# Modulation vectors as finished columns, gates spread by transfers, and other branch ends in a float32 transformer of three layers

## The diff under test

The modulation weights are stored transposed, with inputs along the free dimension, and silu(c) is laid out as one row on all partitions. One VectorE operation with an accumulated sum makes 128 outputs of a modulation vector, as a finished column; the first vector alone is still made by TensorE as a row. Accumulators and TensorE's sums are gone. Gates are written as columns to a buffer in device memory and read back as a row on all partitions. At a branch end x isn't normalised: a diagonal matrix of the reciprocals (128x128) is the moving operand of the eight matmuls that turn it. VectorE takes blocks 0 and 1 in place of 6 and 7, the first two output blocks of a product are computed together block by block of the input, and more `keep_busy` matmuls stand between the tiles. Some weight subtractions change engine or place, and the order of the chunks follows.

```diff
+BY_DVE = [FIRST_CHUNK[name] + i for name, first, n in [("qk1", 0, 2), ("wq", 0, 1), ("wq", 3, 16), ("v", HIGHS, NKEYS + 1), ("out2", 0, HIGHS),
+                                                    ("mlp2", 0, 1), ("mlp2", 3, 64 + 1), ("mlp3", 0, 1), ("mlp3", 3, 64)]
+          for i in range(first, n)]
...
+BLOCK_ORDER = [0, 2, 1, 3, 4, 5, 6, 7]
+DVE_BLOCKS = [0, 1]
+ACT_BLOCKS = [b for b in range(DB) if b not in DVE_BLOCKS]
...
+GATES_DONE = [1, 2, 4, 4, 6, 6]
+A_GATE_ROWS = {0: A_ACC + D, 2: A_XN, 3: A_XN + 2 * D, 4: A_Y2, 5: A_Y2 + D}
...
+            def store_gate(n):
+                column = mod[:, AT[2], :] if n == 0 else mod[:, AT[5], :] if n == 1 else gate[:, n - 2, :]
+                sp.dma_start(gate_store.ap()[n].rearrange("(b p) -> p b", p=P), column, allow_slow_non_contiguous=True)\
+                    .then_inc(S["gate_stored"], 16)
+
+            def load_gate(n):
+                sp.wait_ge(S["gate_stored"], 16 * GATES_DONE[n])
+                sp.dma_start(gate_rows(n), gate_store.ap()[n:n + 1].to_broadcast([P, D])).then_inc(S["gate_rows_ready"], 16)
...
+            def first_pair(c, o, norm):
+
+                ws = [arrived_split(c + i) for i in range(2)]
+                pe.wait_ge(S["out_taken"], o)
+                outs = [out_home(o + i) for i in range(2)]
+                for i, k in enumerate(BLOCK_ORDER):
+                    wait_high(norm, k)
+                    for n, (wh, wl) in enumerate(ws):
+                        pe.matmul(outs[n], wh[:, k * P:(k + 1) * P], HTH[:, k, :], start=i == 0 and n == 0, stop=False, skip_group_check=True)
+                        pe.matmul(outs[n], wl[:, k * P:(k + 1) * P], HTH[:, k, :], start=False, stop=False, skip_group_check=True)
+                    pe.wait_ge(S["ht_low"], DB * norm + i + 1)
+                    for n, (wh, wl) in enumerate(ws):
+                        m = pe.matmul(outs[n], wh[:, k * P:(k + 1) * P], HTL[:, k, :], start=False, stop=i == DB - 1, skip_group_check=True)
+                        if i == DB - 1:
+                            m.then_inc(S["chunk_used"], 1)
+
+            def product(name, n, rhs, norm, between=lambda m: None):
+                first_pair(chunk[name], OUTS[name], norm)
+                for m in range(2, n):
+                    chunk_blocks(chunk[name] + m, out_bank(OUTS[name] + m), rhs)
+                    for i in range(m + 1) if m == 2 else [m]:
+                        between(i)
...
-                        m = pe.transpose(xt(n, b)[:, tile[t]],
-                                         (XN2 if n in (2, 3) else XN)[:, t, b * P:(b + 1) * P], ident)
+                        m = pe.matmul(xt(n, b)[:, tile[t]], (ZN if n == 2 else X)[:, t, b * P:(b + 1) * P], rdiag[:, t, :],
+                                      start=True, stop=True)
...
-            def ada_columns(accs, call):
-
-                n = len(accs)
+            def broadcast_c(layer, bank):
+
                 for b in range(DB):
-                    if b in (2, 5) and call in (5, 8, 9, 10):
-                        keep_busy(2, 13 - SUM_BANK[call])
-                    for v, acc in enumerate(accs):
-                        at = b * n + v
-                        m = pe.matmul(banks[:, SUM_BANK[call], at:at + 1], acc[:, b * P:(b + 1) * P], ones[:, 0:1],
-                                      start=True, stop=True)
-                m.then_inc(S["ada_summed"], 1)
-
-            def ada_row_half(accs, bank, hf):
-                n = len(accs)
-                for v, acc in enumerate(accs):
-                    m = pe.matmul(banks[0:n, bank + hf, :], one_of[:, 5 - v:5 - v + n], acc[:, hf * 512:(hf + 1) * 512],
-                                  start=v == 0, stop=v == n - 1)
-                if hf:
-                    m.then_inc(S["ada_rows_ready"], 1)
-
-            def ada_rows(accs, call):
-
-                if call:
-                    pe.wait_ge(S["mod_ready"], call)
-                for hf in range(2):
-                    ada_row_half(accs, 4, hf)
-
-            def ada_turned(n, call):
-
-                pe.wait_ge(S["ada_rows_taken"], ROW_CALLS.index(call) + 1)
-                for b in range(DB):
-                    m = pe.transpose(banks[:, SUM_BANK[call], b * n:(b + 1) * n], A(ADA_ROWS[call], D)[0:n, b * P:(b + 1) * P], ident[0:n, 0:n])
-                m.then_inc(S["ada_summed"], 1)
-
-            def deep(name, chunks, cols, per=1, ready=None, y=None, rows_after=(), bank=0):
+                    m = pe.matmul(banks[:, bank + b // 4, b % 4 * P:(b % 4 + 1) * P], csilu[:, layer, b:b + 1].to_broadcast([P, P]),
+                                  ident, start=True, stop=True)
+                m.then_inc(S["c_rows_ready"], 1)
...
-            def broadcast_gate(n):
-                pe.wait_ge(S["gate_columns_ready"], n + 1)
-                if n >= 3:
-                    pe.wait_ge(S["gate_rows_taken"], n)
-                for b in range(DB):
-                    m = pe.matmul(banks[:, 4 + b // 4, b % 4 * P:(b % 4 + 1) * P], gate_columns(n)[:, b, :], ident,
-                                  start=True, stop=True)
-                m.then_inc(S["gate_rows_ready"], 1)
...
-            deep("out1", 8, D, ready=lambda k: y_ready(0, k), y=0, rows_after=[(0, 2)])
-
-            def summed_1():
-                pe.wait_ge(S["ada_used"], ADA_BEFORE["wq"])
-                ada_columns([ACC1[:, v, :] for v in range(3, 5)], 2)
-            pe.wait_ge(S["gate_rows_taken"], 1)
-            norm_transpose(1, summed_1)
-            keep_busy(6, 13 - SUM_BANK[2])
-
-            def summed_wq(m):
-                if m == 13:
-                    pe.wait_ge(S["ada_used"], ADA_BEFORE["peer"])
-                    ada_columns([A(first, D) for first in A_ACC_WQ], 3)
-            product("wq", 16, h_rhs, lambda k: h_ready(1, k), summed_wq)
+            deep("out1", 8, D, ready=lambda k: y_ready(0, k), y=0)
+            norm_transpose(1, lambda: keep_busy(13, 6))
+            keep_busy(2, 6)
+
+            product("wq", 16, h_rhs, 1)
...
-            norm_transpose(3, lambda: ada_columns([A(A_ACC2[v], D) for v in (9, 10)], 8))
-            keep_busy(6, 13 - SUM_BANK[8])
+            attention(att2, keys2, lambda s, h: Q2[:, h // 2, :], vals2, {-1: phi_hidden, 0: phi_turned, 1: phi_out})
+            deep("out2", 8, D, ready=lambda k: y_ready(8, k), y=2)
+            norm_transpose(3, lambda: keep_busy(18, 6))
+            keep_busy(2, 6)
...
-            def add_ada(k, w, acc, layer):
-                x = csilu[:, layer, k:k + 1]
-                if k:
-                    m = dve.scalar_tensor_tensor(out=acc, in0=w, scalar=x, in1=acc, op0=ALU.mult, op1=ALU.add)
-                else:
-                    m = dve.tensor_scalar(acc, w, x, None, ALU.mult)
-                m.then_inc(S["ada_used"], 1)
-
-            def mod_columns(vs, call):
-                n = len(vs)
-                vecs = slice(vs[0], vs[-1] + 1, vs[1] - vs[0] if n > 1 else 1)
-                dve.wait_ge(S["ada_summed"], call + 1)
-                dve.tensor_tensor(mod[:, vecs, :], banks[:, SUM_BANK[call], 0:n * DB].rearrange("p (b v) -> p v b", v=n),
-                                  ada_b[:, vecs, :], ALU.add).then_inc(S["mod_ready"], 1)
-                dve.wait_ge(S["mod_ready"], call + 1)
-
-            def ada_piece(i, used, landed, slots, acc, layer, more=0, landed_more=0):
+            def ada_block(w, v, b):
+
+                column = mod[:, AT[v], b:b + 1] if isinstance(v, int) else mod[:, v, b:b + 1].rearrange("p o b -> p (o b)")
+                dve.scalar_tensor_tensor(out=w, in0=w, scalar=1.0, in1=cs[:], op0=ALU.mult, op1=ALU.mult, accum_out=column)\
+                    .then_inc(S["ada_used"], 1)
+
+            def finish(first, n, done):
+
+                dve.wait_ge(S["ada_used"], done)
+                vecs = slice(AT[first], AT[first] + n)
+                dve.tensor_tensor(mod[:, vecs, :], mod[:, vecs, :], ada_b[:, vecs, :], ALU.add).then_inc(S["mod_ready"], 1)
...
-                dst, src = XN2 if k in (3, 4) else XN, ZN if k == 3 else X
-                dve.tensor_scalar(dst[:, t, :], src[:, t, :], small[:, 32 + t:33 + t], None, ALU.mult)\
-                    .then_inc(S["xn_ready"], 1)
+                dve.tensor_scalar(rdiag[:, t, :], ident, small[:, 32 + t:33 + t], None, ALU.mult).then_inc(S["xn_ready"], 1)
...
-                for b in (6, 7):
+
+                def block(b):
                     dve.wait_ge(S["xt_ready"], DB // 2 * n + b // 2 + 1)
                     dve.tensor_scalar(HT[:, b, :], xt(n, b), scl[:, n, b:b + 1],
                                       mod[:, v, b:b + 1], ALU.mult, ALU.add).then_inc(S["ht_by_dve"], 1)
-                for b in (6, 7):
-                    dve.wait_ge(S["ht_by_dve"], 12 * n + b - 5)
-                    dve.tensor_copy(HTH[:, b, :], HT[:, b, :]).then_inc(S["ht_by_dve"], 1)
-
-                for b in range(DB):
-                    if b < 6:
-                        dve.wait_ge(S["hth_by_act"], 6 * n + b + 1)
+
```

(130 more changed lines are left out.)

280 lines of the change are left out of this document (121 added, 159 removed).

## The program it belongs to

```python
# three layers over x (256 x 1024, float32); each has an attention branch and a feed-forward branch
mod = silu(c) @ w_ada + b_ada                  # 1024 -> 6 x 1024 for each layer
sh1, sc1, g1, sh2, sc2, g2 = split(mod, 6)
# layer 1
h = rms_norm(x, norm_attn) * (1 + sc1) + sh1
x = x + g1 * hybrid_mixer(h)                   # 16 heads, 256 keys
h = rms_norm(x, norm_ffn) * (1 + sc2) + sh2
x = x + g2 * peer_ffn(h)                       # scores of 128 x 128 experts, top 16 for each of 8 heads
x = rms_norm(x, norm_final)
# layers 2 and 3 (other c, other w_ada), i = 0, 1
h = rms_norm(x, norm_g[i, 0]) * (1 + sc1) + sh1
x = x + (1 + g1) * rms_norm(mixer_i(h), norm_g[i, 1])
h = rms_norm(x, norm_g[i, 2]) * (1 + sc2) + sh2
x = x + (1 + g2) * rms_norm(relu(h @ w_up[i])**2 @ w_down[i], norm_g[i, 3])
```

## Where the time went without the edit

| | |
|---|---|
| median of three runs | 1740.66 us (1739.9 to 1741.63) |
| profiled execution, span | 1736.1 us |
| TensorE matmul busy | 1675.0 us (96%), 11010 matmuls |
| VectorE busy | 1232.2 us (71%), 2231 instructions |
| ScalarE busy | 915.4 us (53%) |
| GpSimd busy | 513.6 us (30%) |
| chain that ended last | PE 86%; DVE 5%; ACT 4%; DMA 2%; issue 1% |

### Profiler output for the unedited kernel

How to read it: one execution, slowest core, us unless ns; L and a number is a source line. 1 busy time by engine, 2 the same in 40 slices (tenths; PEclk the granted TensorE clock), 3 DMA queues, 4 the chain that set the end, 5 groups by cost and what they waited for, 6 DMA issues and landing times.

```text
span 1736.1 us, 31849 instructions
## 1 busy us (share of the span) xinstructions
PE 1675.0 (96%) x11010; PEld 1480.3 (85%) x11010; DVE 1232.2 (71%) x2231; ACT 915.4 (53%) x1753; POOL 513.6 (30%) x207
## 2 busy tenths in 40 slices
PE   6998999999999999999999999998999999799998
PEld 3966899999999998788888879965899999489997
DVE  5467759689719893877777858846788877656666
ACT  3454544455469994455555555358544445564443
POOL 0961128989875546000000004500200006020000
PEclk9999999999999999999999998989999999899999
DMA  8865655565553334988888655440477764045553
GB/s 335 316 221 195 257 177 182 181 181 182 181 170 119 113 109 160 328 289 290 289 289 287 223 181 150 141 156 1 158 273 276 285 210 143 13 133 184 191 183 109
DMA packets 98424, 341.11 MB, mean 196 GB/s; under 512 B 12147, under 2 KB 16003, under 8 KB 98340
## 3 DMA queue, kind: packets, MB, share of 16 engines
q1 hardware_dynamic: 93988, 336.01, 56.9%
q10 hardware_dynamic: 4352, 4.02, 0.8%
HBM read 337.87 MB, written 1.07 MB: 195 GB/s over the span
## 4 chain that ended last, share of the span: by engine, by line
PE 86%; DVE 5%; ACT 4%; DMA 2%; issue 1%; ACTq 0%; SPq 0%; DVEq 0%
PE banks L644 25%; PE banks L645 25%; PE banks L646 25%; PE banks L985 3%; PE banks L830 1%; PE banks L797 1%; DVE arena L1686 1%; DMA ada_ring<-in_ada 1%; DVE arena L2149 1%; DMA arena<-in_ada 1%; ACT arena L1321 1%; PE banks L846 1%; ACT weights_high L1279 1%; PE banks L715 1%; PE banks L775 1%
## 5 line engine op out<-in xcount | busy, mean ns | idle before, releaser
L600 POOL TENSOR_TENSOR weights_low<-ring,weights_high 128x1024 fp32r<-128x1024 f32 x202 | 512.4, 2550 | 1017.7 <-DVE ht_low L1761 584.7
L1279 ACT ACTIVATE weights_high<-ring 128x1024 fp32r<-128x1024 f32 x480 | 505.8, 1055 | 481.5 <-PE banks L646 475.2
L644 PE MATMUL banks<-ht_high,weights_high 128*128 128x256 f32 x2016 | 583.1, 289 | 3.9 <-DVE ht_low L1761 3.7
L645 PE MATMUL banks<-ht_low,weights_high 128*128 128x256 f32 x2016 | 572.4, 284 | 0.0
L646 PE MATMUL banks<-ht_high,weights_low 128*128 128x256 f32 x2016 | 572.2, 284 | 0.0
L644 PEld LDWEIGHTS banks<-ht_high,weights_high 128*128 128x128 f32 x2016 | 388.8, 193 | 10.1 <-issue 6.1
L645 PEld LDWEIGHTS banks<-ht_low,weights_high 128*128 128x128 f32 x2016 | 388.9, 193 | 2.7
L646 PEld LDWEIGHTS banks<-ht_high,weights_low 128*128 128x128 f32 x2016 | 388.4, 193 | 0.0
L1741 DVE TENSOR_TENSOR weights_low<-ring,weights_high 128x1024 fp32r<-128x1024 f32 x278 | 339.6, 1223 | 44.4 <-ACT weights_high L1279 38.8
L644 PE MATMUL banks<-weights_high,ga_parts 128*128 128x512 f32 x504 | 197.5, 392 | 6.9 <-DVE ga_parts L2061 6.9
L645 PE MATMUL banks<-weights_low,ga_parts 128*128 128x512 f32 x504 | 196.8, 391 | 0.0
(11 more groups left out here) (287 smaller groups left out, 2252.5 us busy)
## 6 DMA issues: line engine op xcount, KB each, us to landing
ring<-in_stream SPq DMA_DIRECT2D x490, 512.0 KB, 3.6
arena<-in_ada SPq DMA_DIRECT2D x88, 512.0 KB, 4.8
ada_ring<-in_ada SPq DMA_DIRECT2D x56, 512.0 KB, 4.4
arena<-bias_rows ACTq DMA_DIRECT2D x1, 2048.0 KB, 16.4
X<-in_x SPq DMA_DIRECT2D x1, 1024.0 KB, 6.2
out<-X SPq DMA_DIRECT2D x4, 256.0 KB, 2.0
arena<-arena ACTq DMA_DIRECT2D x8, 127.5 KB, 6.0
arena<-in_norm_final SPq DMA_DIRECT2D x1, 512.0 KB, 4.6
```

What stands on the lines that cost most here:

```text
L600: pool.tensor_tensor(WL[:, c % SLOTS, :], ring[:, c % SLOTS, :], WH[:, c % HIGHS, :], ALU.subtract)\
L644: pe.matmul(out, wh, xh, start=start, stop=False, **kw)
L645: pe.matmul(out, wh, xl, start=False, stop=False, **kw)
L1279: act.activation(WH[:, c % HIGHS, :], ring[:, c % SLOTS, :], ACT.Copy).then_inc(S["high_ready"], 1)
```

## A guess before measuring

The prediction took TensorE to bound the kernel (1675 us busy of a 1736.1 us span). Matmuls 20 us, branch ends 12.5 us and start 2 us sum to 34.5 us saved: 1706 us, range 1695 to 1723 us.

## Measured

New time over old: 0.989, so faster.

The changed kernel takes 1720.74 us (1717.46 to 1721.86), and the kernel before, run beside it, 1740.28 us: a ratio of 0.989, 95% interval 0.9875 to 0.9906. It is 19.5 us faster; 34.5 us were forecast.

What follows compares the result with a forecast made beforehand.

Steps and rivals of the forecast that it cites:

- the first term: Gate broadcasts, row sums and column sums taken off TensorE, with the short transposes around them: about 20 us saved.
- the other two terms: Five branch ends shorter by 2.5 us each, 12.5 us, and the start shorter by about 2 us.
- matmuls taken off TensorE: Gate broadcasts 11.7 us, row sums 3.8 us, query product's column sums 4 us; with short transposes about 20 us saved.
- 2.5 us at each of five branch ends: Shorter normalisation 0.6 us, higher clock 0.9 us, moved subtraction and shared input blocks about 1 us; 12.5 us in all.
- The 0.9 us for the clock: At each branch end, denser filler keeps TensorE's clock higher: second eight transposes 1.97 us against 1.07 us for the first.
- The start, forecast at 2 us less: At the kernel's start a sum by TensorE goes, saving about 2 us.
- The VectorE operation with a sum, kept at 1.28 us: The 128x1024 operation of the modulation vectors has the same two streams as before, so its 1.28 us median stays.
- The rival that doubled it: Accumulated sum costs 1.2 us more for each of 136 pieces, a third reaching the end, 55 us; slower kernel 0.05.
- the stores of four-byte elements: Six gate stores of 1024 elements hold up the weights' queue, 5 us each, 30 us; slower kernel 0.05.

## Afterwards

### Why the prediction was right in direction and 15 us too optimistic

The forecast was 1706 us with a range of 1695 to 1723 us; the kernel took 1720.7 us, in the range and 19.5 us faster than before instead of 34.5 us. The direction and the first term were right for the reason given; that the time fell into the range is owed to its 17 us of room above the forecast, since the other two terms were both too good. Of the 17.2 us that the profiled executions fell short of the forecast gain, the branch ends with what came back behind them make 10.1 us, the start 4.8 us and the matmuls 1.7 us.

**Main cause, and the step that held: matmuls taken off TensorE, forecast at 20 us.** With gate turns, column sums and row sums put back as matmuls of no use (19.2 us of busy time by the trace) the kernel took 1736.9 us, 0.9994 of the kernel before with an interval that includes 1. The stages that had contained them are 18.3 us shorter in the changed kernel, and 15.7 us of that came back with them. TensorE was busy before and behind them, so that they were not hidden. What the branch ends won (8.5 us) is about what was lost elsewhere: 6.1 us behind the second end, 2.8 us at the start.

**The step that failed most: 2.5 us at each of five branch ends, 12.5 us.** The ends became 8.5 us shorter, and then 6.1 us came back in the product behind the second, so that 2.4 us were left. Of the 8.5 us, 4.0 us are a shorter hole between the last matmul of a branch and the first of the next product, and 4.5 us shorter first two output blocks; which part of the change brought how much was tried for the diagonal alone. Four things explain the miss.

- *One end taken for five.* The 0.9 us for the clock was read at the third end, where the second eight transposes took 1.97 us against 1.07 us for the first. In the kernel before they took 1.09, 1.57, 1.97, 1.55 and 1.10 us at the five ends, so that at two of them there was nothing to win. The clock paid most where the forecast had not looked: behind the second end the first two output blocks took 8.66 us at a granted clock of 0.65 before, and 6.10 us at 1.00 after.
- *GpSimd beside VectorE.* The change gave the second and third chunk of the feed-forward products to GpSimd just when VectorE updates x for the tile that ends last. The second update took 2.84 us where it takes 0.75 us alone. With these subtractions cut to 16 columns two branch ends were 1.9 us shorter each and the kernel took 1716.7 us, 4.0 us less. The Trainium skill ("SBUF — State Buffer", section "Who interferes with whom") says that a VectorE instruction with two SBUF inputs contends with a GpSimd one that reads SBUF, and that the ports that they share are an exclusive lock; the trace agrees, with an update of 0.75 us that ended 0.54 us behind a subtraction of 2.44 us.
- *A new limit behind a shorter hole.* The second branch end shrank by 5.5 us, but the rest of layer 2's input product grew from 55.1 to 61.2 us. GpSimd starts its subtractions when the low part of h is done, at 1046.6 us here, and from there to the value product 62.8 us pass; in the kernel before it started at 1059.1 us and 61.8 us passed. In this stretch TensorE waited 1.4 us for GpSimd and 3.5 us for a chain through VectorE, whose rotary operations (rotations of queries and keys) took up to 2.6 us beside GpSimd in place of 0.4 us; behind the second wait the granted clock was 0.50 for 2.9 us. With the subtractions cut short the changed kernel's stretch was 55.1 us and the kernel before's stayed at 55.3 us. The gain was real and had nowhere to go.
- *A turn of two instructions.* The forecast took the eight matmuls with the diagonal at 1.07 us, as the transposes at the higher clock. They count as 16 instructions and take 1.95 to 2.05 us. The kernel before held the sign: its six gate turns of eight matmuls were recorded as 96 instructions, and one turn took 1.95 us. The clock did rise as forecast (granted 1.00 at this turn, 2.4 GHz, after the denser filler; 0.50, 1.2 GHz, over the 2.0 us of the same turn in the kernel before, down from 1.00 while filler and sums still ran), but that gain was spent on the second instruction. VectorE's 0.46 us and this 0.9 us nearly cancel: with the copy and the transposes back the kernel took 1722.4 us.

**The start, forecast at 2 us less, came out 2.8 us more.** TensorE lays silu(c) out on all partitions first, 5.40 us of matmuls that begin when the constants land at 7.2 us, and it turns x in 3.84 us in place of 1.97 us; both stand ahead of its pieces of the first vector. The sum did go (2.4 us), but VectorE now takes the first vector's column 2.8 us after it is ready, behind the subtraction of the first weight chunk, where before it took the first vectors 0.1 us after TensorE had finished them. Without one of the two layouts the first product started 1.0 us earlier and the kernel took 1720.6 us, too little to be told from the changed kernel; the other parts of the delay were not tried.

**The VectorE operation with a sum, kept at 1.28 us,** took 1.22 us and 0.08 us more to read the sum. The rival that doubled it did not happen, nor did the stores of four-byte elements hold up the weights: ScalarE, which takes every weight chunk in, waited 1.3 us in all for their transfers, in either kernel. VectorE's waits for modulation chunks grew from 43.7 to 54.1 us; whether any of that reached the end was not tried.

### What to carry to other kernels

Where TensorE is busy on both sides of some matmuls, taking them away is worth nearly their distance in time; 19.2 us of them, put back, cost 16.1 us. A hole that is made shorter has to be followed to the next stage: ask which engine starts when the hole ends and how much head start it had. A price read at one place isn't the price at the other four: read the same row at each of them. Before work is moved to GpSimd, look for VectorE operations with all their operands in SBUF in the same microseconds, those with one input too, above all those on the chain.

### What was not expected of the hardware

- A float32 matmul of 128x128 by 128x128 is recorded as two instructions and a transpose of the same size as one: 1.95 us against 1.09 us for eight, both at the full granted clock.
- Beside GpSimd's subtractions (2.4 to 2.6 us each) VectorE operations on SBUF of 0.35 to 0.75 us took 2.55 to 2.67 us, four in a row, two of them with one input and two with two, while one that reads a PSUM bank stayed at 0.41 us.
- With 2.6 us without any matmul the granted clock stood at 0.50 (1.2 GHz) over the next 2.4 us, and eight transposes took 1.97 us; behind 3.5 us without one in another place it was 0.50 too, over the next 2.9 us; with 1.7 us without one it stayed at 1.00.
